# A first norm and modulation streamed tile by tile, norms in halves, and the index's queries ahead of its key

## Chip, cores, metric

One core of a Trainium2 chip runs the kernel. The metric is the device time of one execution in microseconds (us).

## What is computed

A transformer of two like layers and a third block on 512 tokens with 1024 features, in f32. Each layer adds to x a first FFN, a token mixer and a second FFN, each with a norm in front. Shift, scale and gate come from a vector c through a large matrix ("modulation"):

```python
c_act = jax.nn.silu(c)
for l in range(DEPTH):
    mod = c_act @ ada_w[l] + ada_b[l]
    sh1, sc1, g1, sh2, sc2, g2, sh3, sc3, g3 = jnp.split(mod, N_MOD, axis=-1)
    h = modulate(rms_norm(x, norm_ffn1[l]), sh1, sc1)
    x = x + 0.5 * g1[:, None, :] * swiglu(h, ffn1_w_in[l], ffn1_w_out[l])
    h = modulate(rms_norm(x, norm_mix[l]), sh2, sc2)
    x = x + g2[:, None, :] * token_mix(h, cos, sin, mix_w_in[l], ...)
    h = modulate(rms_norm(x, norm_ffn2[l]), sh3, sc3)
    x = x + 0.5 * g3[:, None, :] * swiglu(h, ffn2_w_in[l], ffn2_w_out[l])
```

The mixer picks for each token the best keys by an index (four queries of 64 features, one key, one weight per query), and attends to them; a gated spatial unit is computed beside that. The third block has no modulation, its own mixer, and a norm between it and the layers (the "bridge").

## The kernel before

x lies in SBUF as eight tiles of 128 features x 512 tokens (k or d counts them). Each f32 product is made of three matmuls (`pe_3`, L301 to L303): high x high, low x high, high x low. Weights come in units of 256 output columns (UNIT is 2048 elements a partition, HALF 1024). A unit passes four hands, with two buffers each: SP loads it into `wraw`, ACT rounds it to the high part `wH` (`act_high`, L278), DVE (`dve_low`, L271) or POOL (`pool_low`, L256) subtracts to get `wL`, PE multiplies. A unit of FFN input has two tiles of eight tiles of features, 48 matmuls. Counting semaphores (`full`, `high`, `low`, `mm`) order this; each engine runs its own list in the order written.

**Start.** `setup_block` is a block of its own, ended by a barrier. SP loads positions, constants, c, x whole, biases and four big pieces (`mod_big`) of the modulation matrix. DVE computes the angles, adds the squares that ACT makes, then multiplies sixteen pieces of 128x1024 by c with a sum (`mod_sum`, L911), for shift and scale of the first FFN. The main block then sums over partitions on PE, and applies the norm.

**Norms.** `Norm` spreads over the end of the stage before. With each tile of x updated by DVE (`dve_update`), ACT squares it and DVE adds it to `acc`; the last tile stays by itself in `sq`. PE makes column sums of `acc` (L380) and of the last square (L385), then four filler matmuls (`keep_warm`, L296). DVE forms the variance in two steps (L395, L398), ACT the root (L405), DVE a reciprocal and a Newton step (`newton`, L527 to L533). PE spreads the result over partitions (L411), again with fillers. Then for each tile DVE makes `m_t` (L423), ACT its high part hH (L450), DVE its low part hL (L430), and PE can use the tile. `act_squares` has a flag `early`: for norms ahead of a mixer ACT prepares the next unit before the root. Ahead of a mixer and of a layer's second FFN, DVE does a low part between `dve_rsqrt` and `dve_apply`.

**Mixer.** Unit 0 holds the index's key (doubled) and its weights, unit 1 the queries. `pe_index` weaves a tile of unit 0 with the first of unit 1 and adds the second; then come transposes of the weights, the value rows of the spatial unit (units 2 and 3), and the index's logits, from which DVE selects keys.

## Time and profile before

| | us |
|---|---|
| median of 3 runs | 2948.46 (2945.52 to 2949.88) |
| the profiled execution | 2947.29 |
| its span, first to last instruction | 2945.8 |
| PE busy | 2868.1 |
| DVE busy | 1556.5 |
| ACT busy | 856.0 |

The profile is of one execution. Its page gives sums and shares; the timeline tells when one thing started and what its engine had waited for; the windows give the busy time, the granted clock of TensorE (1.00 is 2.4 GHz, 0.50 is 1.2 GHz) and the DMA rate of a stretch.

### The profile page before, as it was taken

To read this page: it belongs to the slowest core of one execution; us is meant where nothing else is said; L and a number is where in the kernel's file an instruction comes from. 1 tells how busy PE (TensorE), PEld (TensorE's weight loads), DVE (VectorE), ACT (ScalarE), POOL (GpSimd) and SP (SyncE) were. 2 spreads that over 40 slices of the span, in tenths; PEclk is the share of its full clock that TensorE was granted. 3 is DMA by queue.
4 is the path that set the end of the run, shared out by engine and by line. 5 is a ranking of instruction groups with operands and counts; after the bars stand their busy time and mean duration, and the time that the engine had idled before them with its cause. 6 is when DMAs were issued, how large, how long until landed. Compare 5 with 4: busy or idle time off the path is not lost.

```text
span 2945.8 us, 35856 instructions
## 1 busy us (share of the span) xinstructions
PE 2868.1 (97%) x13856; PEld 2366.4 (80%) x13856; DVE 1556.5 (53%) x2207; ACT 856.0 (29%) x974; POOL 246.9 (8%) x109
## 2 busy tenths in 40 slices
PE   4999999999999999999999999999999999999999
PEld 3888878878888788887887788888888878788887
DVE  6644657866533466355786663355333456653232
ACT  3221233342212232122334321243212244432121
POOL 1000005510000000000361000000000013100000
PEclk9999999999999999999999999999999999999999
DMA  5543533225522255253221453232322221123222
GB/s 228 195 176 119 191 126 99 69 72 181 197 73 105 94 179 192 101 206 140 83 68 65 165 197 116 102 122 72 114 86 88 105 86 43 58 100 126 73 93 79
DMA packets 61627, 352.27 MB, mean 120 GB/s; under 512 B 7634, under 2 KB 8018, under 8 KB 34004
## 3 DMA queue, kind: packets, MB, share of 16 engines
q1 hardware_dynamic: 60436, 348.95, 33.1%
q10 hardware_dynamic: 1088, 1.97, 0.4%
q8 instruction: 62, 1.02, 0.1%
q14 instruction: 41, 0.34, 0.0%
HBM read 346.83 MB, written 2.10 MB: 118 GB/s over the span
## 4 chain that ended last, share of the span: by engine, by line
PE 88%; DVE 6%; DVEq 2%; issue 1%; ACT 1%; DMA 0%; SPq 0%; ACTq 0%; POOLq 0%
PE bank L301 28%; PE bank L302 28%; PE bank L303 28%; DVE m_m L1395 2%; DVEq L1394 1%; PE bank L992 1%; PE bank L309 1%; PE bank L969 1%; PE bank L978 0%; DVE m_masks L1405 0%; DVE m_masks L1403 0%; DVE m_masks L1410 0%; DVE m_hL L430 0%; DVE m_x L1061 0%; DVE m_masks L1397 0%
## 5 line engine op out<-in xcount | busy, mean ns | idle before, releaser
L301 PE MATMUL bank<-m_hH,m_wH 128*128 128x512 f32 x2464 | 968.0, 393 | 15.0 <-DVE m_hL L430 12.2
L303 PE MATMUL bank<-m_hH,m_wL 128*128 128x512 f32 x2464 | 961.3, 390 | 0.0
L302 PE MATMUL bank<-m_hL,m_wH 128*128 128x512 f32 x2464 | 961.0, 390 | 0.0
L271 DVE TENSOR_TENSOR m_wL<-m_wraw,m_wH 128x2048 fp32r<-128x2048 f32 (+2 forms) x188 | 468.9, 2494 | 591.9 <-ACT m_wH L278 591.9
L278 ACT ACTIVATE m_wH<-m_wraw 128x2048 fp32r<-128x2048 f32 (+3 forms) x238 | 465.3, 1955 | 917.3 <-PE bank L303 916.2
L301 PEld LDWEIGHTS bank<-m_hH,m_wH 128*128 128x128 f32 x2464 | 464.0, 188 | 118.3 <-issue 20.7
L303 PEld LDWEIGHTS bank<-m_hH,m_wL 128*128 128x128 f32 x2464 | 463.7, 188 | 96.9
L302 PEld LDWEIGHTS bank<-m_hL,m_wH 128*128 128x128 f32 x2464 | 464.2, 188 | 94.5 <-issue 0.2
L301 PE MATMUL bank<-m_guH,m_wH 128*128 128x512 f32 x1248 | 491.6, 394 | 3.2 <-DVE m_x L1061 2.8
L303 PE MATMUL bank<-m_guH,m_wL 128*128 128x512 f32 x1248 | 485.9, 389 | 0.0
L302 PE MATMUL bank<-m_guL,m_wH 128*128 128x512 f32 x1248 | 485.8, 389 | 0.0
L301 PEld LDWEIGHTS bank<-m_guH,m_wH 128*128 128x128 f32 x1248 | 234.2, 188 | 61.1 <-issue 9.8
L303 PEld LDWEIGHTS bank<-m_guH,m_wL 128*128 128x128 f32 x1248 | 234.2, 188 | 49.1
L302 PEld LDWEIGHTS bank<-m_guL,m_wH 128*128 128x128 f32 x1248 | 234.3, 188 | 46.4
L589 ACT ACTIVATE m_sg<-bank 128x512 f32<-128x512 f32 x132 | 78.7, 599 | 424.1 <-PE bank L303 423.7
L911 DVE CUSTOM_DVE_ANT_0 m_mod_w<-m_mod_w,m_c 128x1024 f32<-128x1024 f32 x144 | 171.2, 1223 | 24.3 <-DMA m_mod_w<-in_ada_w 10.9
L622 DVE TENSOR_TENSOR m_gut<-m_sg,bank 128x512 f32<-128x512 f32 x132 | 90.8, 688 | 156.2 <-PE bank L303 152.7
L869 DVE SCALAR_TENSOR_TENSOR m_x<-bank,m_gate,m_x 128x512 f32<-128x512 f32 x56 | 41.8, 749 | 179.9 <-PE bank L303 179.2
L256 POOL TENSOR_TENSOR m_wL<-m_wraw,m_wH 128x1024 fp32r<-128x1024 f32 (+1 forms) x32 | 95.1, 2974 | 276.6 <-ACT m_wH L278 276.6
L626 DVE TENSOR_TENSOR m_guL<-m_gut,m_guH 128x512 f32 (+1 forms) x132 | 91.4, 693 | 16.8 <-issue 1.2
L869 DVE SCALAR_TENSOR_TENSOR m_x<-bank,m_x 128x512 f32<-128x512 f32 x40 | 27.6, 691 | 135.6 <-PE bank L303 135.3
L1986 POOL MEMSET m_other<- 128x1024 f32 x2 | 1.9, 952 | 1117.3 <-DVE m_wL L271 1117.3
(262 smaller groups left out, 2094.6 us busy)
## 6 DMA issues: line engine op xcount, KB each, us to landing
m_wraw<-in_ffn_in SPq DMA_DIRECT2D x132, 1024.0 KB, 4.8
m_mod_w<-in_ada_w SPq DMA_DIRECT2D x144, 512.0 KB, 4.5
m_wraw<-in_ffn_out_a SPq DMA_DIRECT2D x24, 1536.0 KB, 7.9
m_wraw<-in_mix SPq DMA_DIRECT2D x32, 1024.0 KB, 4.7
m_wraw<-in_ffn_out_b SPq DMA_DIRECT2D x24, 1280.0 KB, 5.7
m_wraw<-in_mix SPq DMA_DIRECT2D x24, 512.0 KB, 3.4
m_mod_big<-in_ada_w SPq DMA_DIRECT2D x4, 2048.0 KB, 17.7
m_x<-in_x SPq DMA_DIRECT2D x1, 2048.0 KB, 9.2
```

Source lines behind the costliest of these rows:

```text
L256: nc.gpsimd.tensor_tensor(m.wL[:, j, 0:size], m.wraw[:, j, 0:size], f(m.wH[:, j, 0:size]), ALU.subtract)\
L271: nc.vector.tensor_tensor(m.wL[:, j, 0:size], m.wraw[:, j, 0:size], f(m.wH[:, j, 0:size]), ALU.subtract).then_inc(s.low, 1)
L278: nc.scalar.activation(m.wH[:, j, 0:size], m.wraw[:, j, 0:size], ACT.Copy).then_inc(s.high, 1)
L301: nc.tensor.matmul(out, a[0], b[0], start=first, stop=False)
L302: nc.tensor.matmul(out, a[0], b[1], start=False, stop=False)
L303: return nc.tensor.matmul(out, a[1], b[0], start=False, stop=last)
L589: nc.scalar.activation(m.sg[:, j], m.bank[j][:], ACT.Silu).then_inc(s.silu, 1)
L622: nc.vector.tensor_tensor(m.gut[:, j], m.sg[:, j], m.bank[2 + j][:], ALU.mult).then_inc(s.ufree, 1)
L626: nc.vector.tensor_tensor(m.guL[:, tile + j], m.gut[:, j], f(m.guH[:, tile + j]), ALU.subtract).then_inc(s.gu, 1)
L869: nc.vector.scalar_tensor_tensor(out=m.x[:, d], in0=m.bank[4 + d % 4][:], scalar=gate(d), in1=m.x[:, d], op0=ALU.mult, op1=ALU.add).then_i ...
L911: return nc.vector.tensor_tensor_reduce(out=w, in0=w, in1=m.c[:], scale=1.0, scalar=0.0, op0=ALU.mult, op1=ALU.add, accum_out=m.red[:, k:k ...
L1395: nc.vector.max(m.m8[:], score[i])
```

## The change

- `setup_block` is replaced by a class `Start` in the main block. Modulation pieces of 128x1024 for tile k come in eight slots, in order of k, woven with loads of x in two halves and the first two units. DVE multiplies the pieces of a tile just before it makes that tile's `m_t`; ACT makes the tile's factor. All eight squares are kept (`sq8`), and PE sums each by itself; sixteen fillers stand before the spread and ten behind it. POOL makes no low part there any more.
- The first FFN's first two units are woven (`pe_woven`): per tile k all four output tiles, twelve matmuls, then three fillers.
- Every later norm handles its last tile in halves of 256 tokens: update, square and column sums. `newton` takes its reciprocal of the variance instead of the root.
- The flag `early` goes: ACT makes the root before the next unit. Ahead of a mixer DVE's low parts come after the apply.
- Ahead of the second FFNs (both layers and the third block) DVE's low part is split (`dve_low_half`): one half between the two steps of the variance, one after Newton.
- In the mixer unit 0 is now the queries; the key is half a unit, loaded as 512-byte rows; the transposes move behind the rows of unit 2, and ACT's two copies of the key wait for them.

```diff
+def dve_low_half(dve, nc, m, s, u, j, e):
+    at = slice(e * HALF, (e + 1) * HALF)
+    dve.wait_ge(s.high, u + 1)
+    one = nc.vector.tensor_tensor(m.wL[:, j, at], m.wraw[:, j, at], f(m.wH[:, j, at]), ALU.subtract)
+    if e == 1:
+        one.then_inc(s.low, 1)
...
+    def halves(self, d):
+        w = self.tokens
+        return [slice(0, w)] if d < KD - 1 else [slice(0, w // 2), slice(w // 2, w)]
...
+            if self.q is not None and tt % (tiles // 2) == 0:
+                pe.wait_ge(s.sq, self.SQUARES * self.q + KD + tt // (tiles // 2))
             mm = nc.tensor.matmul(m.bank[self.banks[1]][:, tt:tt + 1], m.sq[:, 1, tt * P:(tt + 1) * P], m.one, start=True, stop=True)
...
+            between()
         dve.wait_ge(s.ss, 2 * self.n + 2)
...
+    dve.drain()
+    nc.vector.reciprocal(t, v)
+    dve.drain()
     dve.wait_ge(roots, count)
-    nc.vector.reciprocal(r, r)
+    nc.vector.tensor_tensor(t, r, t, ALU.mult)
     dve.drain()
-    nc.vector.scalar_tensor_tensor(out=t, in0=r, scalar=-0.5, in1=r, op0=ALU.mult, op1=ALU.mult)
+    nc.vector.scalar_tensor_tensor(out=v, in0=t, scalar=-0.5, in1=r, op0=ALU.mult, op1=ALU.mult)
     dve.drain()
-    nc.vector.tensor_tensor(t, t, v, ALU.mult)
-    dve.drain()
-    return nc.vector.scalar_tensor_tensor(out=r, in0=t, scalar=1.5, in1=r, op0=ALU.add, op1=ALU.mult)
+    return nc.vector.scalar_tensor_tensor(out=r, in0=v, scalar=1.5, in1=t, op0=ALU.add, op1=ALU.mult)
...
+    def pe_woven(self, pe, nc, m, s, u, f, waits):
+        pe.wait_ge(s.silu, f + 2)
+        pe.wait_ge(s.ufree, f + 2)
+        for k in range(KD):
+            waits(k)
+            for e in range(2):
+                if k == 0:
+                    pe.wait_ge(s.low, u + e + 3)
+                for j in range(2):
+                    at = k * COLS + j * P
+                    w = m.wH[:, e, at:at + P], m.wL[:, e, at:at + P]
+                    mm = pe_3(nc, m.bank[2 * e + j][:], w, (m.hH[:, k], m.hL[:, k]), k == 0, k == KD - 1)
+                    if k == KD - 1:
+                        mm.then_inc(s.mm, 1)
+            keep_warm(nc, m, 5, 3 if k < KD - 1 else 0)
...
         for q in range(OUT_UNITS):
-            size = UNIT_B if q < OUT_UNITS - 2 else self.ahead
...
+def dve_update_tile(nc, m, s, d, gate, after):
+    parts = after.halves(d) if after else [slice(0, T)]
+    for e, at in enumerate(parts):
+        nc.vector.scalar_tensor_tensor(out=m.x[:, d, at], in0=m.bank[4 + d % 4][:, at], scalar=gate(d), in1=m.x[:, d, at],
+                                       op0=ALU.mult, op1=ALU.add).then_inc(s.y if e == len(parts) - 1 else s.half, 1)
...
         self.pe_index(pe, nc, m, s, proj)
-        pe.wait_ge(s.ev, 2)
+        rows(2)
+        pe.wait_ge(s.ev, 4)
         at = slice(HD, HD + IDX_HEADS)
         for tt in range(TT):
             mm = nc.tensor.transpose(m.bank[7][:, tt * IDX_HEADS:(tt + 1) * IDX_HEADS], m.ix[at, 2, tt * P:(tt + 1) * P],
                                      m.ident[at, at])
         mm.then_inc(s.wt, 1)
-        rows(2)
...
     def pe_index(self, pe, nc, m, s, proj):
-        pe.wait_ge(s.low, self.u0 + 3)
+        proj.pe_tiles(pe, nc, s, 0, lambda k: proj.pe_first(pe, s, k))
         pe.wait_ge(s.low, self.u0 + 4)
-        def tile(k, slot, at, bank, done):
-            lo = k * COLS + at
-            mm = pe_3(nc, m.bank[bank][:], (m.wH[:, slot, lo:lo + P], m.wL[:, slot, lo:lo + P]), proj.h(k),
-                      k == 0, k == KD - 1)
-            if k == KD - 1:
-                mm.then_inc(s.mm, done)
         for k in range(KD):
-            proj.pe_first(pe, s, k)
-            tile(k, 0, HD, 0, 2)
-            tile(k, 1, 0, 2, 1)
-        for k in range(KD):
-            tile(k, 1, P, 3, 1)
+            at = slice(k * P, (k + 1) * P)
+            mm = pe_3(nc, m.bank[2][:], (m.wH[:, 1, at], m.wL[:, 1, at]), proj.h(k), k == 0, k == KD - 1)
+        mm.then_inc(s.mm, 2)
...
-        act.wait_ge(s.mm, 4 + 2 * u0 + 2)
-        nc.scalar.activation(m.ix[:, 2], m.bank[0][:], ACT.Copy).then_inc(s.ev, 2)
-        act_next(act, nc, m, s, u0, UNIT)
-        cols(1, m.ix, 0)
+        cols(0, m.ix, 0)
+        act.wait_ge(s.mm, 4 + 2 * u0 + 4)
+        nc.scalar.activation(m.ix[:, 2], m.bank[2][:], ACT.Copy).then_inc(s.ev, 2)
+        act_next(act, nc, m, s, u0 + 1, UNIT)
         act.wait_ge(s.ev, 4)
         act.wait_ge(s.clear, 1)
         queue_swap(act, m.other, m.ix, 3, s.swap[0])
         act.wait_ge(s.rope, 1)
+        act.wait_ge(s.wt, 1)
         act.dma_start(f(m.ixH[HD:P, 2]), f(m.ixH[0:HD, 2])).then_inc(s.dup, 16)
...
     after.act_square(act, nc, m, s, 2 * q + 1)
-    if after.early:
-        act_next(act, nc, m, s, u, size)
     if q == OUT_UNITS - 1 and after.n is not None:
         after.act_sqrt(act, nc, m, s)
-    if not after.early:
-        act_next(act, nc, m, s, u, size)
+    act_next(act, nc, m, s, u, size)
...
+class Start:
...
+    def sp(self, sp, s):
+        m, a = self.m, self.a
+        def pieces(k):
+            for e, chunk in enumerate((N_MOD - 1, N_MOD - 2)):
+                n = 2 * k + e
+                if n >= START_SLOTS:
+                    sp.wait_ge(self.taken, n - START_SLOTS + 1)
+                sp.dma_start(m.mod_big[:, n % START_SLOTS], a["ada_w"][LAYERS - 1, chunk, k]).then_inc(self.big[n % START_SLOTS], 16)
+        def unit(j):
+            sp.wait_ge(s.low, j + 1)
+            sp.dma_start(m.wraw[:, j, 0:UNIT], a["ffn_in"][j]).then_inc(s.full[j], 16)
+        sp.dma_start(m.c[:], a["c"].partition_broadcast(P)).then_inc(self.c, 16)
+        sp.dma_start(m.mod_b[:, LAYERS - 1], a["ada_b"][LAYERS - 1]).then_inc(self.bias, 16)
+        sp.dma_start(m.gains[:, 0], a["gains"][0]).then_inc(self.bias, 16)
+        sp.dma_start(m.cst[:], a["constants"]).then_inc(self.ld, 16)
+        pieces(0)
+        sp.dma_start(m.pos[:], a["positions"].partition_broadcast(P)).then_inc(self.pos, 16)
+        pieces(1)
+        for j in range(2):
+            sp.dma_start(m.x[:, 4 * j:4 * j + 4], a["x"][:, 4 * j:4 * j + 4]).then_inc(self.x[j], 16)
+        pieces(2)
+        unit(0)
+        unit(1)
+        for k in range(3, KD):
+            pieces(k)
...
+    def act(self, act, s, norm, hH, shift):
+        nc, m = self.nc, self.m
+        act.wait_ge(self.c, 16)
+        nc.scalar.activation(m.c[:], m.c[:], ACT.Silu).then_inc(self.sil, 1)
+        self.act_factors(act, 0)
+        self.act_factors(act, 1)
+        for d in range(KD):
+            if d % 4 == 0:
+                act.wait_ge(self.x[d // 4], 16)
+            nc.scalar.activation(m.sq8[:, d], m.x[:, d], ACT.Square).then_inc(self.sq, 1)
+        act_high(act, nc, m, s, 0, 0, 0, UNIT)
+        self.act_factors(act, 2)
+        norm.act_sqrt(act, nc, m, s)
+        act_high(act, nc, m, s, 1, 1, 0, UNIT)
+        for k in range(KD):
+            if k > 2:
+                self.act_factors(act, k)
+            norm.act_tile(act, nc, m, s, k, hH, shift)
+        act.wait_ge(self.ms, 1)
+        act.wait_ge(self.ang, 1)
+        nc.scalar.activation(m.sin[:], m.sin[:], ACT.Sin)
+        nc.scalar.activation(m.cos[:], m.cos[:], ACT.Sin, scale=-1.0, bias=m.halfpi[:])
...
+    def dve_pieces(self, dve, k):
+        nc, m = self.nc, self.m
+        b = m.mod_b[:, LAYERS - 1]
+        sums = ((0.0, m.red[:, k:k + 1]), (b[:, (N_MOD - 2) * KD + k:(N_MOD - 2) * KD + k + 1], m.mod[:, k:k + 1]))
+        for e, (begin, to) in enumerate(sums):
+            n = 2 * k + e
+            w = m.mod_big[:, n % START_SLOTS]
+            dve.wait_ge(self.big[n % START_SLOTS], 16 * (n // START_SLOTS + 1))
+            nc.vector.tensor_tensor_reduce(out=w, in0=w, in1=m.c[:], scale=1.0, scalar=begin, op0=ALU.mult, op1=ALU.add,
+                                           accum_out=to).then_inc(self.taken, 1)
+        dve.drain()
...
+        def row(k):
+            dve.wait_ge(self.factors, k + 1)
+            norm.dve_scale(dve, nc, m, s, k, scale)
+        low = lambda k: norm.dve_low(dve, nc, m, s, k, hL(k), hH(k), shift)
+        self.dve_pieces(dve, 0)
+        self.dve_pieces(dve, 1)
+        self.dve_angles(dve)
+        self.dve_pieces(dve, 2)
+        norm.dve_rsqrt(dve, nc, m, s)
+        dve_low(dve, nc, m, s, 0, 0, UNIT)
+        row(0)
+        row(1)
+        low(0)
+        row(2)
+        low(1)
+        dve_low(dve, nc, m, s, 1, 1, UNIT)
+        low(2)
+        for k in range(3, KD):
+            self.dve_pieces(dve, k)
+            row(k)
+            if k > 3:
+                low(k - 1)
+        low(KD - 1)
...
+        for d in range(KD):
+            pe.wait_ge(self.sq, d + 1)
+            for tt in range(TT):
+                mm = nc.tensor.matmul(sums[:, tt:tt + 1], m.sq8[:, d, tt * P:(tt + 1) * P], m.one, start=False,
+                                      stop=d == KD - 1 and tt == TT - 1)
+        mm.then_inc(s.ss, 2)
+        keep_warm(nc, m, norm.warm_bank, norm.warm[1])
+        norm.pe_spread(pe, nc, m, s)
...
-        self.norms = [Norm(n, n - 1 if l else None, n, y0=y - KD), Norm(n + 1, n, n + 1, y0=y + KD, early=True),
-                      Norm(n + 2, n + 1, n + 2, y0=y + 3 * KD)]
-        self.ffn1 = Ffn(2 * l, u + L_FFN1, y, self.norms[0], self.norms[1], UNIT)
+        self.start = None if l else Start(nc, m, a)
+        self.norms = [Norm(n, n - 1, n, y0=y - KD, seam=n - 1) if l else FirstNorm(0, None, 0, warm=(0, 16, 10)),
+                      Norm(n + 1, n, n + 1, y0=y + KD, seam=n),
+                      Norm(n + 2, n + 1, n + 2, y0=y + 3 * KD, seam=n + 1)]
+        self.ffn1 = Ffn(2 * l, u + L_FFN1, y, self.norms[0], self.norms[1], UNIT, second=HALF, start=not l)
...
+        sp_unit(sp, m, s, a["mix"][l, 1], u + L_MIX, UNIT)
+        sp.wait_ge(s.low, u + L_MIX + 2)
+        sp.dma_start(m.wraw[:, 1, 0:HALF].rearrange("p (k c) -> p k c", k=KD),
+                     a["mix"][l, 0].rearrange("p (k c) -> p k c", k=KD)[:, :, HD:HD + P]).then_inc(s.full[1], 16)
...
+            self.norms[0].dve_rsqrt(dve, nc, m, s)
+            self.norms[0].dve_apply(dve, nc, m, s, hH, hL, scale, self.shift(0), u + L_FFN1 + 1)
         self.ffn1.dve(dve, nc, m, s, gate, self.mod1, half_gate=2, then=lambda: self.dve_scale_of(dve, 1))
         self.norms[1].dve_rsqrt(dve, nc, m, s)
-        dve_low(dve, nc, m, s, u + L_MIX + 1, 1, UNIT)
-        self.norms[1].dve_apply(dve, nc, m, s, hH, hL, scale, self.shift(3), u + L_MIX + 2)
+        self.norms[1].dve_apply(dve, nc, m, s, hH, hL, scale, self.shift(3))
+        dve_low(dve, nc, m, s, u + L_MIX + 1, 1, HALF)
+        dve_low(dve, nc, m, s, u + L_MIX + 2, 0, UNIT)
         self.mix.dve(dve, nc, m, s, lambda d: m.mod[:, 5 * KD + d:5 * KD + d + 1])
         self.dve_scale_of(dve, 2)
-        self.norms[2].dve_rsqrt(dve, nc, m, s)
+        low = lambda e: dve_low_half(dve, nc, m, s, u + L_FFN2, 0, e)
         dve.wait_ge(s.low, u + L_FFN2 + 2)
-        dve_low(dve, nc, m, s, u + L_FFN2, 0, UNIT)
+        self.norms[2].dve_rsqrt(dve, nc, m, s, lambda: low(0))
...
```

## Rows read from the trace of the kernel before

**Rows 1.** The page, part 1, busy time of each engine.

```profile
PE 2868.1 (97%) x13856; PEld 2366.4 (80%) x13856; DVE 1556.5 (53%) x2207; ACT 856.0 (29%) x974; POOL 246.9 (8%) x109
```

**Rows 2.** Timeline 0 to 62: start us, us, engine, line, what, idle before.

```profile
5.00 0.42 DVE L1892 CAST m_ang<-m_pos 128x512 f32<-128x512 int32 x1
...
9.88 0.69 DVE L1906 SCALAR_TENSOR_TENSOR m_turn<-m_ang 128x512 f32<-128x512 f32 x1
...
17.80 1.23 DVE L911 CUSTOM_DVE_ANT_0 m_mod_big<-m_mod_big,m_c 128x1024 f32<-128x1024 f32 x1
...
37.59 1.84 PE L380 MATMUL bank<-m_ones,m_acc 128*128 128x1 f32 x8 [37.59 <-PEq L1870]
...
41.00 2.05 PE L296 MATMUL bank<-m_warm 128*128 128x512 f32 x4
...
44.03 9.49 POOL L256 TENSOR_TENSOR m_wL<-m_wraw,m_wH 128x2048 fp32r<-128x2048 f32 x2 [43.51 <-ACT m_wH L278]
...
44.34 1.17 PE L296 MATMUL bank<-m_warm 128*128 128x512 f32 x4
...
49.71 4.36 DVE L430 SCALAR_TENSOR_TENSOR m_hL<-m_t,m_mod,m_hH 128x512 fp32r<-128x512 f32 x1
...
60.13 0.39 PE L301 MATMUL bank<-m_hH,m_wH 128*128 128x512 f32 x1
...
60.81 0.39 PE L301 MATMUL bank<-m_hH,m_wH 128*128 128x512 f32 x1
```

**Rows 3.** Windows: stretch, length, busy PE, PEld, DVE, ACT, POOL, clock, DMA share, GB/s.

```profile
2.00:4.00 2.00, 0.00 (x0) 0.00 (x0) 0.00 (x0) 0.09 (x1) 0.00 (x0) 1.00 0.63 219
...
24.00:26.00 2.00, 0.00 (x0) 0.00 (x0) 2.00 (x5) 0.00 (x0) 0.00 (x0) 1.00 1.02 408
...
57.00:58.00 1.00, 1.00 (x4) 0.81 (x3) 1.00 (x3) 0.59 (x1) 0.00 (x0) 0.53 0.90 352
```

**Rows 4.** Timeline 1017 to 1031, a plain seam.

```profile
1019.09 0.75 DVE L869 SCALAR_TENSOR_TENSOR m_x<-bank,m_gate,m_x 128x512 f32<-128x512 f32 x1 [4.59 <-PE bank L303]
...
1019.88 0.63 ACT L362 ACTIVATE m_sq<-m_x 128x512 f32<-128x512 f32 x1 [6.17 <-DVE m_x L869]
...
1020.52 1.28 ACT L405 ACT_TABLE_LOAD   x1
...
1020.56 1.05 PE L385 MATMUL bank<-m_ones,m_sq 128*128 128x1 f32 x8 [0.72 <-ACT m_sq L362]
...
1021.84 0.20 ACT L405 ACTIVATE m_nr<-m_nv 128x4 f32<-128x4 f32 x1
...
1022.82 0.16 DVE L533 SCALAR_TENSOR_TENSOR m_nr<-m_nt,m_nr 128x4 f32<-128x4 f32 x1
...
1024.23 1.41 DVE L423 SCALAR_TENSOR_TENSOR m_t<-m_x,m_A,bank 128x512 f32<-128x512 f32 x2 [1.25 <-PE bank L411]
...
1026.66 0.47 PE L301 MATMUL bank<-m_hH,m_wH 128*128 128x512 f32 x1 [1.54 <-DVE m_hL L430]
```

**Rows 5.** Timeline 408 to 445, the seam before the first mixer.

```profile
413.93 0.75 DVE L869 SCALAR_TENSOR_TENSOR m_x<-bank,m_gate,m_x 128x512 f32<-128x512 f32 x1 [4.59 <-PE bank L303]
...
415.25 1.89 ACT L278 ACTIVATE m_wH<-m_wraw 128x2048 fp32r<-128x2048 f32 x1
...
421.76 1.41 DVE L423 SCALAR_TENSOR_TENSOR m_t<-m_x,m_A,bank 128x512 f32<-128x512 f32 x2
```

**Rows 6.** Timeline 649 to 664, the seam before the first layer's second FFN.

```profile
651.13 0.75 DVE L869 SCALAR_TENSOR_TENSOR m_x<-bank,m_mod,m_x 128x512 f32<-128x512 f32 x1 [0.52 <-PE bank L303]
...
654.95 2.29 DVE L271 TENSOR_TENSOR m_wL<-m_wraw,m_wH 128x2048 fp32r<-128x2048 f32 x1
...
657.16 1.40 DVE L423 SCALAR_TENSOR_TENSOR m_t<-m_x,m_A,bank 128x512 f32<-128x512 f32 x2
```

**Rows 7.** Timeline 430 to 482, DVE alone, the mixer's first projections.

```profile
431.24 1.62 DVE L430 SCALAR_TENSOR_TENSOR m_hL<-m_t,m_mod,m_hH 128x512 fp32r<-128x512 f32 x2
...
437.20 2.29 DVE L271 TENSOR_TENSOR m_wL<-m_wraw,m_wH 128x2048 fp32r<-128x2048 f32 x1 [4.34 <-ACT m_wH L278]
```

268 lines of the change are left out of this document (134 added, 134 removed).

## The prediction

> **What bounds the kernel now.** I began with the page's busy times [rows 1]: PE 2868.1 of 2945.8 us. A kernel with PE at 97% can be shortened in the places where PE waits or does filler only, so I looked at those alone: the first 60 us, and the eight norms between stages ("seams"), where nothing of the next stage can start before the norm of x is known.
>
> The start, in the timeline [rows 2]: the sum over tokens begins on PE at 37.59, the first real matmul comes after 49, and then the stream stutters. To have one number I take the virtual start of a full-rate stream: the matmul at 60.13 is the 25th real one (the first of the fifth feature tile, six to a tile), spacing at full rate is 0.227 us (three from 60.13 to 60.81), so the stream as good as began at 60.13 - 24 x 0.227 = **54.7 us**. What holds it there is DVE: angles from 5.0 to 10.6, six additions of squares, then sixteen modulation pieces of 1.15 us from 17.8 to 37.1, after which come the norm and two low parts on POOL (9.49 us). While POOL runs, DVE's hL of 0.74 us took 4.36.
>
> The seams: at an ordinary one [rows 4] the last update of x starts at U = 1019.09 and the first matmul of the next stage at 1026.66: 7.57 us. The chain is update 0.75, square 0.63, then two ways side by side (column sums 1.05 on PE and the variance on DVE; the table load 1.28 on ACT), which both end at U+2.7; square root at U+2.75; Newton steps to U+3.89; spread over partitions; m_t at U+5.14; first matmul 2.43 later. At the seam before a mixer [rows 5] the first m_t is at U+7.83, because ACT does a 1.89 us high part before the table load, and DVE a low part before m_t. At the seam before a second FFN [rows 6] it is at U+6.03: DVE's low part of 2.29 us lies in front.
>
> **The start, part by part.** The barrier and the setup block go; modulation is woven with the first two units, one tile of features k at a time. I walk through it with durations of rows 2 and rates of rows 3 (from about 2.9 us on, 408 GB/s: 1.28 us for a 512 KB piece). Megabytes in queue order: c 0.52, small ones 0.18, pieces 0 1.05, positions 0.26, pieces 1 1.05, x 2.10, pieces 2 1.05, two units 2.10, pieces 3 to 7 5.24. So the first half of x lands at 2.9 + 4.11/0.408 = 13.0, the second at 15.6, pieces 2 at 18.1, unit 1 at 23.2, pieces 7 at 36.1. DVE: pieces 0 and 1 as they land (to 11.7), angles 5.6 us to 17.3, pieces 2 to 19.6. None of that is the bound: ACT squares are 0.63 at most [rows 4], done by 18.1, but each of the eight tiles now has its own column sums on PE. Sixteen instructions of that kind went by between 37.59 and 41.00, 1.70 for eight (busy 1.84), against a busy time of 1.05 in a warm seam [rows 4]. Eight tiles from 13.6 on: 13.6 + 8 x 1.70 = **27.2**. I take the slow price, since the same instructions at 37.6 did not speed up and the filler behind them at 41.00 still took 2.05 for four, 0.43 apart; at 44.34 four took 1.17. The fast price gives 21.
>
> Then sixteen filler matmuls, queued ahead of the spread on PE; the DVE/ACT root needs only 1.4 us and waits behind them. Half at 0.43, half at 0.23: 5.2 us, to 32.4; spread 1.2: first m_t at R = 33.6. DVE's order from R: two m_t, hL0 at R+2.25, m_t 2, hL1, low of unit 1 (2.29, [rows 6]) at R+6.0, hL2 R+6.8, then for k = 3 to 7 two pieces, one m_t, one hL: 2 x 1.15 + 0.73 + 0.74 + 0.1 = 3.9 each; the last hL at R+26.1. PE: twelve matmuls a tile (2.73) plus three fillers (0.68) is 3.4, so DVE paces it to k = 6, and PE ends at about R+31.4 = 65.0. The second unit's part of k = 0 waits for the low at R+6.0: 2.4 us of idle PE.
>
> The woven pair has a price of its own. Both wH buffers come free only at its end. Behind it unit 2 needs its high (ACT, after two Silus: ends 1.2 after the pair) and its low (2.29), so PE stands 3.5 us; before, this lay under the other unit's 10.9 us. The stream goes on at 68.5. The two units are 96 matmuls, 21.8 us: virtual start 46.7. Two holes of 2.4 and 3.5 us: in the one behind the filler of 44.34, which ended at 45.5, the granted clock fell to 1.2 GHz, and it was still there for most of the stretch 57 to 58 [rows 3], some 3.6 us after the last stutter of the stream. One such fall costs half of 3.6, 1.8 us; I count one. **Virtual start 48.5, gain 6.2 us.** From below: a fall in both holes, unit 2's load late (SP's issues for pieces 7 wait for pieces 3 to be taken, at R+8, and unit 2's load is queued behind; about 50 us, so in time), DVE 10% dearer: gain 2. From above, warm sums: gain 12. POOL's lows are gone, and with them the stalls of hL; ACT's sines follow the last tile (1.28 + 1.2) and end before the first Silu is due at 63; if that cover is gone, they cost up to 1.
>
> **The seams.** Halves of the last tile: update of a half is about 0.16 + 0.30 (0.16 is an operation of four columns, the last Newton step of [rows 4]), so the second half ends at U+0.87, its square (0.4) at U+1.31 in place of 1.42. The table load follows it: root at U+2.64 in place of 2.75. The half columns bring the variance 0.5 us earlier, but that is not what ends last any more: next late is the table load. Gain 0.11, bounds -0.1 (two more fixed costs) and +0.5. Newton: the reciprocal now lies under the root, and one of four steps leaves the chain, which from the root's start to the end of the last step takes 1.14: 0.25. So 0.36 at three plain seams (two norms, the bridge; the bridge, limited by sixteen instructions of column sums, as much): **1.1 us**. The Trainium skill (ScalarE: Activation LUTs, What ACT_TABLE_LOAD costs) puts a change of table at about 2.66 us, load and drain; here the root starts 0.04 us after a load of 1.28, so the measurement decides, and by the page's figure no seam would be as short as it is.
>
> Before the mixers (two seams): ACT goes straight to the root, and DVE's low moves behind the apply. They become plain: m_t at 5.14 - 0.36 = U+4.78 in place of 7.83, **3.05 each, 6.1**. A cold clock in the spread, as it ran here before, would take back 0.9. The low moved away is that of the key, half a unit, 1.2 us at the end of the apply, which lasts from 421.76 to 432.86 [rows 5, 7]: 11.1 + 1.2 = 12.3 after the first m_t; PE wants it after 48 matmuls, 2.4 + 10.9 = 13.3. Hidden by 1.0. Unit 2 of the mixer follows: its high now comes after two evictions instead of one, so its low starts at about 437.8 by the old times in place of 437.20 [rows 7] and ends at 440.1; PE wants it at 440.6 (72 matmuls after 424.2, which is 2.43 after 421.76). Hidden by 0.5; without that cover it costs what is missing. ACT's wait for the transposes, now behind the first value rows, holds the two copies of the key (and queued behind them the Gelu evictions) by some 0.3 us, of 11 to spare. The key's load, now in 512-byte rows, is issued a whole unit ahead of need. The count of matmuls is the same.
>
> Before the second FFNs (three seams [rows 6]): half of the low (1.2) is put between the two variance steps, the other half after Newton. The variance then comes at U+2.96 instead of 2.72, its hole being half a us too small; Newton ends U+3.9, second half to 5.1, m_t at U+5.15 in place of 6.03: 0.9; the one of the second part has no scale step in front, 1.0. **2.8 us.** The low half waits for the unit's high, done a unit earlier.
>
> **Sum.** 6.2 + 1.1 + 6.1 + 2.8 = 16.2, less 0.7 for a cold spread in some seams: **15.5 us**. The profiled execution took 2947.29 (span 2945.8 and 1.5 around it); I subtract from the median shown, 2948.46, which lies 1.2 above it and in the middle of its three runs: **2933 us**.
>
> **Rivals.**
> A, warm sums. If the clock rises during the eight groups of sums, they keep up with ACT and end near 21 to 22, R comes 6 us earlier, and the gain is 21 to 22: 2927. For it: continuous work for 14 us where the old sums lasted 3.4. Against it: those 3.4 us changed nothing. 0.17.
> B, the stream's restart is dearer: two falls of the clock, the hole behind the pair longer than 3.5 us because gates and modulation pairs crowd DVE. The start gives 2 and the seams 8.5: 2938. 0.15.
> C, the other side: the woven pair never gets warm, since it has a hole or filler at every tile. At 0.427 each matmul (the cold spacing of rows 2) a tile takes 5.1 + 1.3; from R+2.3, with the wait at R+6.0, that ends at 87, the hole and the rise bring the stream to 92.7, virtual start 70.9: 16.2 later than now, less 9.4 of the seams: 2955. It decides only if PE stays at 1.2 GHz for the whole pair; if half of it, the kernel is still faster. Against it: the old stream, once without a hole, was warm by 58 [rows 3], and from k = 3 on the new one is nearly dense. The Trainium skill (TensorE: Matmul & The Clock Gate, HAM oscillation) tells of kernels whose every K tile starts cold since it waits for its transfer; by that rule this would be the outcome. 0.05.
> D, the start does not shorten at all, its DMAs or DVE's pieces being slower than walked, and the seams give 9: 2939 to 2942. 0.06.
> E, the mixers' long DVE chain meets POOL once more (4.36 instead of 0.74 us, as at 49.71) in each layer: 2940. 0.03.
>
> **How the numbers follow.** Forecast 0.54 with its own range 2928 to 2936. About 0.2% (5.9 us, so 2942.6) is what a measurement can tell. All but C and a part of D, E and B's tail are faster by more: faster 0.90, same 0.06, slower 0.04. The range takes in A and B: 2924 to 2940.
>
> **What would show it.** Right: sums on PE from 13.6 to 27, filler of sixteen before the spread, m_t near 33.6, a hole of 2 to 2.5 us within k = 0 and one of 3 to 4 us after the 96th matmul; m_t at U+4.8 in the plain seams and those before the mixers, U+5.0 to 5.2 before the second FFNs; the table load ending last; no new wait of PE for the first units of a mixer. Wrong: sums of less than 1.1 us a tile (A), spacing of 0.43 beyond k = 2 (C), a wait of PE for the low of the key or of mixer unit 2.

## The result and the profile after

The changed kernel takes 2944.27 us (median of 12 runs, 2943.01 to 2947.12), the kernel before 2948.38 (12 runs, 2945.18 to 2950.82): ratio 0.9985, 95% interval 0.9978 to 0.9992. That is a gain of 4.1 us where 15.5 were forecast, outside the range. The profiled execution took 2943.44, its span is 2941.7 against 2945.8, again 4.1, so this trace can be used to find the missing 11 us.

The page's busy line, beside [rows 1]:

```profile
PE 2890.5 (98%) x13945; PEld 2386.0 (81%) x13945; DVE 1547.3 (53%) x2210; ACT 859.9 (29%) x993; POOL 237.5 (8%) x107
```

PE is busy 22 us longer in a span 4 us shorter, as it runs more sums and fillers; busy time says nothing here. The start in the timeline, beside [rows 2]:

```profile
15.72 2.19 ACT L1966 ACTIVATE m_sq<-m_x 128x512 f32<-128x512 f32 x4 [2.10 <-DMA m_x<-in_x]
...
30.08 5.52 PE L305 MATMUL bank<-m_warm 128*128 128x512 f32 x16
...
35.44 1.05 PE L432 MATMUL bank<-m_cst,m_nr 128*128 128x128 f32 x8
...
36.62 1.41 DVE L444 SCALAR_TENSOR_TENSOR m_t<-m_x,m_A,bank 128x512 f32<-128x512 f32 x2 [3.02 <-PE bank L432]
...
42.49 0.51 PE L310 MATMUL bank<-m_hH,m_wH 128*128 128x512 f32 x1 [1.69 <-DVE m_wL L280]
...
61.23 1.62 DVE L451 SCALAR_TENSOR_TENSOR m_hL<-m_t,m_mod,m_hH 128x512 fp32r<-128x512 f32 x2
...
66.57 1.28 ACT L647 ACT_TABLE_LOAD   x1 [1.95 <-PE bank L312]
67.87 1.08 ACT L647 ACTIVATE m_sg<-bank 128x512 f32<-128x512 f32 x2
...
70.78 2.29 DVE L280 TENSOR_TENSOR m_wL<-m_wraw,m_wH 128x2048 fp32r<-128x2048 f32 x1 [7.93 <-ACT m_wH L287]
...
73.13 0.80 PE L310 MATMUL bank<-m_hH,m_wH 128*128 128x512 f32 x1 [4.63 <-DVE m_wL L280]
...
80.27 0.39 PE L310 MATMUL bank<-m_hH,m_wH 128*128 128x512 f32 x1
```

To be read: x is squared from 15.72 (forecast 13.0), and the first norm's m_t comes at R = 36.62 (33.6). From 42.49 on no PE row of the pair has idle time in front of it; the pair ends where the idle time before 73.13 begins, at 68.50. Then PE stands 4.63 us, and the matmul at 80.27 is the 22nd behind the pair. By the prediction's own measure the full-rate stream began at 80.27 - (96 + 21) x 0.227 = 53.7; in the kernel before it was 54.7, and 48.5 was forecast.

Windows of the same trace (columns as in [rows 3]):

```profile
2.00:4.00 2.00, 0.00 (x0) 0.00 (x0) 0.00 (x0) 0.16 (x1) 0.00 (x0) 1.00 0.88 278
4.00:6.00 2.00, 0.00 (x0) 0.00 (x0) 0.17 (x1) 1.06 (x1) 0.00 (x0) 1.00 0.91 262
6.00:8.00 2.00, 0.59 (x2) 0.50 (x2) 0.45 (x2) 0.00 (x0) 0.00 (x0) 1.00 0.99 333
8.00:10.00 2.00, 0.00 (x0) 0.00 (x0) 2.00 (x3) 0.39 (x1) 0.00 (x0) 1.00 0.94 227
10.00:12.00 2.00, 0.00 (x0) 0.00 (x0) 0.25 (x3) 0.00 (x0) 0.00 (x0) 1.00 1.05 427
...
70.00:72.00 2.00, 0.00 (x0) 0.00 (x0) 1.22 (x1) 2.00 (x2) 0.00 (x0) 0.77 0.03 8
...
76.00:78.00 2.00, 2.00 (x7) 1.54 (x6) 2.00 (x4) 0.00 (x0) 0.00 (x0) 0.52 0.00 0
```

The DMAs move 227 to 333 GB/s up to 10 us, not the 408 of [rows 3], and the clock is at 1.2 GHz from the hole behind the pair until about 77.9.

The first layer's seam before its second FFN and then a plain seam, timeline, beside [rows 6] and [rows 4]:

```profile
649.88 0.16 DVE L414 TENSOR_SCALAR m_nt<-bank 128x4 f32<-128x4 f32 x1 [0.54 <-issue]
...
650.12 1.23 DVE L271 TENSOR_TENSOR m_wL<-m_wraw,m_wH 128x1024 fp32r<-128x1024 f32 x1
651.26 0.15 DVE L419 SCALAR_TENSOR_TENSOR m_nv<-bank,m_nt 128x4 f32<-128x4 f32 x1
651.45 0.20 ACT L426 ACTIVATE m_nr<-m_nv 128x4 f32<-128x4 f32 x1 [0.62 <-DVE m_nv L419]
...
652.45 2.08 PE L432 MATMUL bank<-m_cst,m_nr 128*128 128x128 f32 x8 [1.17 <-DVE m_nr L571]
...
654.57 1.41 DVE L444 SCALAR_TENSOR_TENSOR m_t<-m_x,m_A,bank 128x512 f32<-128x512 f32 x2 [1.03 <-PE bank L432]
...
657.00 0.77 PE L310 MATMUL bank<-m_hH,m_wH 128*128 128x512 f32 x1 [0.77 <-DVE m_hL L451]
657.57 0.63 PE L311 MATMUL bank<-m_hL,m_wH 128*128 128x512 f32 x1
...
1018.50 0.88 DVE L925 SCALAR_TENSOR_TENSOR m_x<-bank,m_gate,m_x 128x256 f32<-128x256 f32 x2 [4.59 <-PE bank L312]
...
1019.84 1.28 ACT L426 ACT_TABLE_LOAD   x1
...
1021.13 0.20 ACT L426 ACTIVATE m_nr<-m_nv 128x4 f32<-128x4 f32 x1
...
1023.27 1.41 DVE L444 SCALAR_TENSOR_TENSOR m_t<-m_x,m_A,bank 128x512 f32<-128x512 f32 x2 [1.25 <-PE bank L432]
```

The plain seam does what was forecast: the load still ends last, the root is at U+2.63, m_t at U+4.77. The other one doesn't (U = 648.20). The low half delays the variance and with it the root to U+3.25. The spread is cold: it takes 2.08 us, where a warm one takes 1.16. m_t is at U+6.37 instead of U+5.15, and the stage behind runs its first matmuls 0.43 apart or more (657.00, 657.57).

**Where the time went.** The lead is how much earlier than before the same point is reached (U before minus U after). At the eight seams, in order of time, m_t is read as in [rows 4]. The gain of a seam is how much earlier after U the next stage's first matmul starts, which is within 0.02 us of what m_t gains:

| seam | m_t after U: before, after | gain of the seam | lead at U |
|---|---|---|---|
| before mixer, layer 1 | 7.83, 5.70 | 2.13 | 0.83 |
| before 2nd FFN, layer 1 | 6.03, 6.37 | -0.34 | 2.93 |
| plain | 5.14, 4.77 | 0.37 | 0.59 |
| before mixer, layer 2 | 7.83, 5.69 | 2.13 | 0.76 |
| before 2nd FFN, layer 2 | 6.03, 6.04 | -0.02 | 2.93 |
| bridge | 7.24, 6.99 | 0.23 | 4.19 |
| plain, third block | 5.07, 4.64 | 0.43 | 4.44 |
| before 2nd FFN, third block | 5.99, 5.60 | 0.38 | 3.45 |

So the start gained 1.0, the seams 5.3, and 2.2 were lost within stages whose work is the same. Three stages make most of that up: -2.0 in the second FFN of layer 1 (2.59 behind its seam, 0.59 at the next), +1.3 in the second FFN of layer 2 (where the kernel before ran 3.4 us of the stream at 1.2 GHz, from 1631 to 1635), and -1.4 in the third block's mixer. In the first of them the clock was low for ten microseconds:

```profile
651.00:652.00 1.00, 0.28 (x2) 0.00 (x0) 0.76 (x5) 0.55 (x2) 0.00 (x0) 0.68 0.00 0
...
661.00:662.00 1.00, 1.00 (x5) 0.82 (x4) 1.00 (x2) 0.49 (x1) 0.00 (x0) 0.70 0.00 0
```

Windows of 1 us laid over every seam give the stretches at 1.2 GHz; 1 minus the clock, summed over the windows of a stretch and doubled, is its length: 3.4, 6.8 or 10.2 us. Here it lasted 10.2 us, where the kernel before had 3.4.

### The profile page after: what moved, and what is told of

The parts are those of the page before. It is cut to its first block, busy times and chain, and to the rows that moved or that the text cites. A ratio compares the mean times of both kernels' runs of the same rounds, so it can differ in the third digit from the quotient of the medians.

```text
span 2941.7 us, 36064 instructions
## 1 busy us (share of the span) xinstructions
PE 2890.5 (98%) x13945; PEld 2386.0 (81%) x13945; DVE 1547.3 (53%) x2210; ACT 859.9 (29%) x993; POOL 237.5 (8%) x107
## 3 DMA queue, kind: packets, MB, share of 16 engines
q8 instruction: 63, 1.03, 0.1%
## 4 chain that ended last, share of the span: by engine, by line
PE 89%; DVE 6%; DVEq 2%; issue 1%; ACT 1%; DMA 0%; SPq 0%; ACTq 0%
PE bank L310 28%; PE bank L311 28%; PE bank L312 28%; DVE m_m L1451 2%; DVEq L1450 1%; PE bank L1057 1%; PE bank L318 1%; PE bank L1034 1%; PE bank L432 0%; PE bank L2066 0%; PE bank L1043 0%; DVE m_masks L1461 0%; DVE m_masks L1459 0%; DVE m_masks L1453 0%; DVE m_mod_big L2016 0%
## 5 line engine op out<-in xcount | busy, mean ns | idle before, releaser
L280 DVE TENSOR_TENSOR m_wL<-m_wraw,m_wH 128x2048 fp32r<-128x2048 f32 (+3 forms) x187 | 464.5, 2484 | 590.7 <-ACT m_wH L287 590.7
L925 DVE SCALAR_TENSOR_TENSOR m_x<-bank,m_gate,m_x 128x512 f32<-128x512 f32 (+1 forms) x68 | 48.3, 718 | 194.5 <-PE bank L312 193.7
L256 POOL TENSOR_TENSOR m_wL<-m_wraw,m_wH 128x1024 fp32r<-128x1024 f32 (+1 forms) x30 | 85.7, 2856 | 234.4 <-ACT m_wH L287 234.4
L925 DVE SCALAR_TENSOR_TENSOR m_x<-bank,m_x 128x512 f32<-128x512 f32 (+1 forms) x42 | 27.8, 666 | 135.6 <-PE bank L312 135.3
```

Of the source, the lines that this page charges most:

```text
L256: nc.gpsimd.tensor_tensor(m.wL[:, j, 0:size], m.wraw[:, j, 0:size], f(m.wH[:, j, 0:size]), ALU.subtract)\
L280: nc.vector.tensor_tensor(m.wL[:, j, 0:size], m.wraw[:, j, 0:size], f(m.wH[:, j, 0:size]), ALU.subtract).then_inc(s.low, 1)
L925: nc.vector.scalar_tensor_tensor(out=m.x[:, d, at], in0=m.bank[4 + d % 4][:, at], scalar=gate(d), in1=m.x[:, d, at], op0=ALU.mult, op1=ALU ...
```

## Experiments

**The seams alone.** The old `setup_block`, the old order of the first two units and POOL's low part, with all new norms and mixers:

```diff
-        self.start = None if l else Start(nc, m, a)
+        self.start = None
-      ... FirstNorm(0, None, 0, warm=(0, 16, 10))
+      ... Norm(0, None, 0, y0=-KD)
+    setup_block(nc, m, a)
```

> The changed kernel with the old setup block and the old first units; the seams, the mixer's order and Newton are the new ones. Theory T (the traces of both kernels, laid side by side, put about 1 us of the gain in the start and 5.3 in the seams, of which falls of the clock elsewhere take some back): 4 to 6 us below the kernel before, and at the first real matmul of the first FFN within 0.5 us of it. Rival (the seams bring nothing, the gain is in the start): no difference from before, and the lead of the changed kernel gone.

2943.33 us (10 runs, 2942.39 to 2947.16), ratio 0.9983 [0.9973, 0.9992]: what the whole change gives, within the intervals. Seam gains 2.14, -0.03, 0.36, 2.12, -0.02, 0.24, 0.43, 0.38, the same but for one. Its profile too has the clock low for 10.2 us from 653.0, behind the split low. The new start is worth about nothing by these medians, and the loss in layer 1 does not come from it. One expectation was missed: the first real matmul came 0.94 us later than in the kernel before (50.21 for 49.27), though the start is the same code. A difference of 1 us between two starts is thus no more than what two profiles of one start can differ by, and that holds for the 1.0 above.

**Warm sums.** Rival A put to the test: fillers in front of the sums.

```diff
+        keep_warm(nc, m, norm.warm_bank, 20)
         for d in range(KD):
+            keep_warm(nc, m, norm.warm_bank, 1)
             pe.wait_ge(self.sq, d + 1)
```

> The changed kernel with twenty filler matmuls on PE ahead of the first column sums and one ahead of each of the eight groups. Theory T (the sums of the start run at 1.2 GHz, which makes 1.73 us a tile): with fillers a tile takes 0.93 + 0.23, the sums end near 25.6 instead of 30.1, the sixteen fillers take 3.7 instead of 5.4, the first m_t comes 5 to 6 us earlier, and the first stage keeps 4 to 6 of them. Rival 1 (the sums are slow by themselves, whatever the clock): 1.73 + 0.23 a tile, everything 2 us later. Rival 2 (the sums are not what DVE waits for): the sums end earlier and m_t does not.

Timeline of this kernel, PE, then two of its windows:

```profile
16.17 1.05 PE L2068 MATMUL bank<-m_ones,m_sq 128*128 128x1 f32 x8 [2.65 <-ACT m_sq L1966]
...
19.50 1.70 PE L2068 MATMUL bank<-m_ones,m_sq 128*128 128x1 f32 x8
...
39.53 1.41 DVE L444 SCALAR_TENSOR_TENSOR m_t<-m_x,m_A,bank 128x512 f32<-128x512 f32 x2 [4.28 <-PE bank L432]
```

```profile
17.00:18.00 1.00, 1.00 (x8) 0.96 (x7) 0.87 (x2) 0.69 (x3) 0.00 (x0) 0.72 1.01 414
...
24.00:26.00 2.00, 2.00 (x10) 1.90 (x10) 0.00 (x0) 1.98 (x3) 0.00 (x0) 0.50 0.99 401
```

PE stood 2.65 us between the twenty fillers and the sums, since x was not there. The first tile's sums are warm (1.05). Then the clock falls at 17.4, and it stays low for 20.5 us, through all other sums and most of the sixteen fillers, with PE busy without a break. So one filler of 512 columns a tile between the one-column sums (each with its own load of weights) did not bring the clock back. Whether the sums would have stayed warm without the 2.65 us of idle time in front is open, as every start here has such an idle time. m_t came 2.9 us later than in the changed kernel. My theory that fillers would keep the sums warm fell; that cold sums are this stage's state, as I had taken it, stands. One run: 2944.27 us.

**Not woven.** The first two units one after the other, six fillers between tiles, and unit 1's low part behind the last tile:

```diff
-        (self.pe_woven if self.start else self.pe_group)(pe, nc, m, s, self.u0, self.f0, first)
+        def first(k):
+            if self.start and k:
+                keep_warm(nc, m, 5, 6)
+            pe.wait_ge(s.hl, 8 * a + k + 1)
+        self.pe_group(pe, nc, m, s, self.u0, self.f0, first)
```

> The changed kernel with the first two units one after the other instead of woven (six fillers between two tiles of features), and the low part of unit 1 after the last tile. Theory T (weaving sets both weight buffers free at once, which costs the hole of 4.8 us behind the pair and the fall of the clock in it): no hole behind the pair, the stream at full rate from the second unit on, the first mixer's seam 2 to 3 us earlier than in the changed kernel. Rival (the hole is paid anyway, since then the tiles of unit 0 leave PE idle three quarters of the time and the clock falls there): the same or up to 3 us later.

There is no hole behind the pair and no fall of the clock before 416.8, but 0.8 to 0.9 us of waiting at each of four tiles, in the timeline of PE:

```profile
48.62 0.50 PE L310 MATMUL bank<-m_hH,m_wH 128*128 128x512 f32 x1 [0.76 <-DVE m_hL L451]
```

The 118th real matmul starts at 80.25 (80.27 in the changed kernel), and the lead at the first seam is 0.96, against 0.83: weaving saves and costs the same. Only here does DVE's 3.9 us a tile hold PE up; in the woven pair PE never waited for a tile from 42.49 on, since twelve matmuls and three fillers a tile filled its time. The one run took 2942.36; at the seam in layer 1 the clock was low for 3.4 us this time, and the 2 us stayed.

**Table load.** The sines moved behind the squares, Silu's table loaded ahead of the pair's end, and the first pair of Silus taken out of the loop so that no load stands before it:

```diff
         for d in range(KD):
             ... ACT.Square).then_inc(self.sq, 1)
+        (the two Sin activations)
...
-        (the two Sin activations)
+        nc.scalar.activation(m.first[:], m.zero[:], ACT.Silu)
```

> The changed kernel with the sines right behind the squares (ACT idle there, its table still the first one), a Silu of one column behind the last tile, and the first pair of Silus outside the loop, so that no table load lies between the last matmul of the pair and the Silu. Theory T (the load of 1.28 us behind the wait is part of the hole): hole 3.5 instead of 4.8 us, restart 1.3 us earlier relative to the pair's end. The clock may still fall. Rival (the hole is set by something else, unit 2's arrival or DVE): the hole stays 4.8.

Timeline of this kernel:

```profile
66.42 1.28 ACT L647 ACTIVATE m_sg<-bank 128x512 f32<-128x512 f32 x2 [2.88 <-PE bank L312]
69.53 2.29 DVE L280 TENSOR_TENSOR m_wL<-m_wraw,m_wH 128x2048 fp32r<-128x2048 f32 x1 [6.72 <-ACT m_wH L287]
...
71.88 0.80 PE L310 MATMUL bank<-m_hH,m_wH 128*128 128x512 f32 x1 [3.46 <-DVE m_wL L280]
```

With no table load the hole is 3.46 us, the 3.5 of the forecast; the load alone made the rest. The clock was low for 3.4 us instead of 6.8, so the lead at the first seam is 2.94, 2.1 more for 1.2 us less hole (1.6 more than in a second profile of the changed kernel, below). One run, 2942.03; the low clock of 10.2 us in layer 1 was there again.

**x first.** x queued right behind c:

```diff
         sp.dma_start(m.c[:], a["c"].partition_broadcast(P)).then_inc(self.c, 16)
+        (the two loads of x)
         sp.dma_start(m.mod_b[:, LAYERS - 1] ...
...
-        (the two loads of x, behind pieces 1)
```

ACT squares before it makes the first factors.

> The two loads of x are queued right behind c, ahead of all modulation pieces, and ACT squares them before it makes the first factors. Theory 'x comes late': with 2.6 MB ahead of its end in place of 4.6, at the rates read in the changed kernel (278, 262, 333 GB/s up to 8 us) the first half lands near 7.5 us in place of 15.7, eight groups of sums of 1.73 end near 21.5, m_t of tile 0 comes near 28 in place of 36.62, unless DVE (pieces 0, 1 and the angles, done near 20) holds it. The first norm's row of work stays the same length; the virtual start of the stream comes 7 to 8.5 us earlier (near 45.5), and the seam before the first mixer too. Rival 'the woven pair is held by its pieces and units': then the first m_t comes early, but the last hL stays near 62.8 since pieces 3 to 7 do not come earlier, and the gain at the first seam is under 3 us. Rival 'sums bind by PE alone': squares at 7.5 but m_t no more than 3 us earlier.

Timeline of this kernel:

```profile
8.04 2.19 ACT L1964 ACTIVATE m_sq<-m_x 128x512 f32<-128x512 f32 x4 [1.54 <-DMA m_x<-in_x]
...
11.93 13.79 PE L2066 MATMUL bank<-m_ones,m_sq 128*128 128x1 f32 x64
...
32.32 1.41 DVE L444 SCALAR_TENSOR_TENSOR m_t<-m_x,m_A,bank 128x512 f32<-128x512 f32 x2 [1.50 <-PE bank L432]
...
68.78 0.79 PE L310 MATMUL bank<-m_hH,m_wH 128*128 128x512 f32 x1 [4.62 <-DVE m_wL L280]
```

x came at 8.04 as expected, but the sums began at 11.93: PE's zeroing of the bank waited for DVE's copy of the filler tile, and that for constants now queued behind x. The rest follows at a distance of 4.3 us: m_t 36.62 to 32.32, restart 73.13 to 68.78, lead at the first seam 5.17 for 0.83. Both rivals (a gain under 3 us, m_t at most 3 us earlier) fell: what sets the start is when x is there and the row of sums begins. One run, 2940.78.

**Seam fillers.** Six fillers behind the sums and eight behind the spread, in place of four and four, in all later norms:

```diff
-    ... warm=(0, 4, 4), warm_bank=2, banks=(6, 5, 7)):
+    ... warm=(0, 6, 8), warm_bank=2, banks=(6, 5, 7)):
```

> All later norms get six fillers behind the column sums and eight behind the spread in place of four and four. Theory 'the clock falls in the seam because PE idles in it': with the idle stretches filled, the spread takes 1.16 us instead of 2.08 in the seams before mixers and second FFNs (0.9 earlier m_t in up to five seams), and the stretch at half clock after the first layer's second-FFN seam (651 to 662 in the changed kernel) shrinks or goes, worth 2 us: leads larger by up to 6 us in all. Rival 'the fall comes on a beat of its own, whatever stands in the seam': spreads stay at 2.08 in most seams, and extra fillers cost up to 0.5 us a seam where they are still running when hL is ready: leads equal or 1 to 3 us smaller.

Timeline of PE in this kernel, the same seam (U = 647.62):

```profile
651.87 1.16 PE L432 MATMUL bank<-m_cst,m_nr 128*128 128x128 f32 x8 [0.71 <-DVE m_nr L571]
...
655.50 0.47 PE L310 MATMUL bank<-m_hH,m_wH 128*128 128x512 f32 x1 [0.62 <-DVE m_hL L451]
```

DVE's order is that of the changed kernel, only the fillers differ, and at this seam (and its like in layer 2) there is no fall at all: PE's idle times are 0.71 and 0.62 instead of 1.17 and 0.77, m_t comes at U+5.44 instead of U+6.37, and the 2 us of the stage behind are there. The spread is warm here (1.16), and also in layer 2, where m_t comes at U+5.12. At the bridge the larger number did harm: the seam lost 1.96 instead of gaining 0.23. Part of that is the clock, as the bridge lost 0.81 with four fillers too in a second profile of the changed kernel. The rest is that the six fillers, then cold, still ran when Newton ended at 2002.23, so the spread began at 2003.33. Before the mixers nothing changed (2.14 each). One run, 2939.54. Both theories had a part: the long fall went, and the spreads before the mixers stayed cold.

**The low part whole again**, between Newton and the apply, as a single run and then in nine:

```diff
-        low = lambda e: dve_low_half(dve, nc, m, s, u + L_FFN2, 0, e)
         dve.wait_ge(s.low, u + L_FFN2 + 2)
-        self.norms[2].dve_rsqrt(dve, nc, m, s, lambda: low(0))
-        low(1)
+        self.norms[2].dve_rsqrt(dve, nc, m, s)
+        dve_low(dve, nc, m, s, u + L_FFN2, 0, UNIT)
```

> Only the split of the low part ahead of the three second FFNs is undone: DVE makes it whole between Newton and the apply. If the split is worth what was priced (0.9 each), m_t comes at U+5.7 to 6.0 in place of U+5.15. If the low half between the two steps of the variance only delays the root and the rest of the clock's fall takes the gain, as the changed kernel showed (m_t at U+6.37, 6.04 and 5.60), then here m_t comes at U+5.6 to 6.0 in all three, the root at U+2.64 instead of 3.25 and 2.92, and the whole is within 1 us of the changed kernel.

> The kernel with the whole low part, now timed against the kernel before. The one look gave 2939.87, 4.4 us under the median of the changed kernel. If the split low part is what made the clock's fall three times as long in the first layer's second FFN, and started a further one in the third block's mixer, the median is 2940 to 2941 and the profile again shows no more than 3.4 us at half clock at that seam. If that look was a lucky one, the median is 2942.5 to 2944 and the long stretch is back.

Timeline of the second of these:

```profile
650.73 0.20 ACT L426 ACTIVATE m_nr<-m_nv 128x4 f32<-128x4 f32 x1
...
651.65 2.07 PE L432 MATMUL bank<-m_cst,m_nr 128*128 128x128 f32 x8 [0.49 <-DVE m_nr L571]
...
653.77 1.41 DVE L444 SCALAR_TENSOR_TENSOR m_t<-m_x,m_A,bank 128x512 f32<-128x512 f32 x2
...
656.20 0.47 PE L310 MATMUL bank<-m_hH,m_wH 128*128 128x512 f32 x1 [0.87 <-DVE m_hL L451]
656.51 0.39 PE L311 MATMUL bank<-m_hL,m_wH 128*128 128x512 f32 x1
```

U is 648.09 here. The root is back at U+2.64, m_t at U+5.68, the clock is low for 3.4 us, and the first matmuls run at full rate. Nine runs: 2941.15 (2939.65 to 2945.65), ratio 0.9978 [0.9968, 0.9988]; the single run gave 2939.87. Against their own runs of before the changed kernel gains 4.1 us and this one 6.9 (2948.05 less 2941.15). The two intervals overlap a little, so the 2.8 us rest on the two traces as much: in both the seam gains 0.35 to 0.37 and no lead is lost behind it (3.14 and 3.39, then 3.18 and 3.41 at the next U). I had expected the single run within 1 us of the changed kernel; it was 4.4 us below. In nine runs 2940 to 2941 was expected if the split makes the long stretch, 2942.5 or more if the single run was lucky; the median lies at the edge of the first. The split, priced at a gain of 2.8, cost about as much.

**The same kernel again**, nothing altered:

> The changed kernel once more, with nothing altered. If the falls of the clock are set by the kernel's own work, they are where they were: 70.9 to 77.7, 415.9 to 419.2, 651.3 to 661.7, 2416.5 to 2419.8. If they come at chance phases, one or more of them has another length (3.4, 6.8 or 10.2 us) or is missing, and leads at the seams differ by 1.7 us from one profile to the next.

2944.76. The low clock of 10.2 us at 651 and of 6.8 us at 70.9 is there again, the same in both profiles of this kernel. Others are not fixed: at 2002 and 2415 it was low for 6.8 us this time (3.4 in the first profile), at 2475 not at all, and the lead is 1.33 instead of 0.83 at the first seam and 1.83 instead of 3.45 at the last. Single profiles of one kernel differ by 1.7 us and more from that alone. The same shows in the third block's mixer. There PE stands 3.04 us in every kernel for the gates' sigmoid. In the profile of the kernel before no fall of the clock goes with it, in that of the changed kernel one does. The first row is of the kernel before, the second of the changed kernel:

```profile
2421.46 4.53 PE L1531 MATMUL bank<-m_xb,m_gatew 128*128 128x512 f32 x10 [3.04 <-ACT m_rg L1568]
```

```profile
2416.59 5.95 PE L1587 MATMUL bank<-m_xb,m_gatew 128*128 128x512 f32 x10 [3.04 <-ACT m_rg L1624]
```

It is the same hole, and 1.4 us dearer. Of all thirteen profiles three had no fall there, six had 3.4 us and four 6.8; the whole low part had none in its first profile and 3.4 us in the second, so the split does not decide it.

**Together.** Table, x first, seam fillers and the whole low part; then the same without the seam fillers:

> Four edits together: x ahead of the pieces, the sines behind the squares and Silu's table loaded ahead of the first pair, six and eight fillers in the later norms, the low part ahead of the second FFNs whole again. Beside the changed kernel: 4.0 us at the start from x (seen alone as a lead of 5.2 in place of 0.8 to 1.3 at the seam before the first mixer), 2.1 from the table, 2 from the first layer's second FFN with no long stretch at half clock, and up to 1.4 from the missing fall in the third block's mixer. If these add up: 2944.3 - 9.5 = 2934.5 to 2936. Rival 'falls move elsewhere': each change of phase brings another stretch at half clock, and the sum is 2937 to 2940, no better than the fillers or the low part alone.

> The four edits together without the additional fillers in the seams (four and four stay). The fillers cost 2 us at the bridge in their own run (first matmul at U+11.6 in place of 9.6 before) and gave 0.5 in seams before second FFNs over the whole low part (0.58 and 0.90 in place of 0.37 each). If the whole low part alone keeps the long fall away, this kernel is equal to the one with all four edits or up to 1.5 us faster: 2934 to 2936. If fillers are needed for that once the start has moved, the long fall returns and it is 2 to 3 us slower.

| kernel | median, runs | ratio to before |
|---|---|---|
| changed kernel | 2944.27, 12 | 0.9985 [0.9978, 0.9992] |
| seams alone | 2943.33, 10 | 0.9983 [0.9973, 0.9992] |
| whole low | 2941.15, 9 | 0.9978 [0.9968, 0.9988] |
| four edits | 2937.61, 5 | 0.9956 [0.9942, 0.9969] |
| without seam fillers | 2934.36, 5 | 0.9949 [0.9935, 0.9962] |

The four edits were expected at 2934.5 to 2936 if their gains add up, and at 2937 to 2940 if falls of the clock move elsewhere. 2937.61 lies in the second range, and its profile has falls at 1011.9 and 2367.0, in two plain seams where the changed kernel's has none; they lose 0.87 and 0.50. Without the seam fillers the median came as expected (2934 to 2936), with no long stretch in layer 1, but falls in the same two plain seams are there too (they lose 0.55 and 0.03). This kernel beats both, 13.7 us under the kernel before (2948.05 in the runs beside it), and its interval and the changed kernel's do not meet. From its timeline:

```profile
67.49 0.80 PE L310 MATMUL bank<-m_hH,m_wH 128*128 128x512 f32 x1 [3.46 <-DVE m_wL L280]
```

The stream goes on 5.6 us earlier than in the changed kernel, the lead is 7.39 at the first seam and 12.44 at the last. That is more than the start that was forecast (6.2), reached by two edits that the change did not have. Both edits to the start were seen to work in their own runs, with 4.3 and 2.1 us of lead. In the kernel with all four edits the bridge lost 1.96 again; the intervals of the last two kernels overlap, so they are not ranked for certain.

## Why the prediction was wrong

Of the 15.5 us forecast 11.4 are missing: 5.2 at the start, 0.1 at the plain seams, 1.1 before the mixers, 2.8 before the second FFNs, and 2.2 within stages, for which the forecast had no term.

**The start (6.2 forecast, 1.0 measured).** The walk held in its order, but four terms were too small. They add to the 5.2 us missed:
- Arrival of x: the sums ran from 16.41 instead of 13.6. A tile took 1.73 and the fillers 5.5, nearly as forecast, and R was 3.0 late. The step that failed is 408 GB/s from 2.9 us on; the trace has 227 to 333 up to 10 us. I had read a rate in a stretch with large loads alone and used it where a broadcast, constants and integer positions are mixed in. With x directly behind c it moved 383 GB/s from 4 to 6 us and 418 from 6 to 8; what slows the other order was not separated further.
- The pair: R+31.9 instead of R+31.4, 0.5. The reason given for its length did not hold: DVE was to pace PE to k = 6, and PE did not wait for it once from 42.49 on. What made the pair long was PE's late start into it and its own 3.4 us a tile, 0.7 of them fillers.
- The hole: 4.63 instead of 3.5, 1.1. I placed the sines' load and said that they end before Silu is due, and did not count that Silu must then load its own table again, after PE's last tile. The experiment on the table gave 3.46.
- The clock: 22 matmuls took 7.14 us to the start of the last, 21 x 0.227 would be 4.8, so 2.4 instead of 1.8.

**The plain seams and the bridge (1.1).** Right: 0.37, 0.43 and 0.23, sum 1.03, with the table load ending last. Here too the root starts 1.29 us after the start of its load (1019.84, 1021.13). The Trainium skill (ScalarE: Activation LUTs, What ACT_TABLE_LOAD costs) puts 2.66 us on a change of table; here the measured 1.29 decides.

**Before the mixers (6.1, less the cold spread).** The mechanism was right, at 2.13 each; the missing 0.9 each is the cold spread (2.08 for 1.16), which I had named. I took 0.7 off for it in all, and it was 1.8 here. In three of the experiments' profiles one such spread was warm, and the seam then gained 3.05 to 3.07, the value priced. No wait for the low of the key or of mixer unit 2 appeared.

**Before the second FFNs (2.8).** Wrong: measured were -0.34, -0.02 and 0.38, nothing in sum, and 2.0 more were lost in the stage behind the first, so that the change lost there in all. Two steps failed.

The first is that m_t was taken to wait for DVE's low alone, with a warm spread behind Newton (m_t at U+5.15). Two rows of the kernel before, at the seams in layer 1 and in the third block, and two of the changed kernel in layer 2 (U = 1620.44):

```profile
655.07 1.92 PE L411 MATMUL bank<-m_cst,m_nr 128*128 128x128 f32 x8 [0.38 <-DVE m_nr L533]
...
2578.02 2.08 PE L411 MATMUL bank<-m_cst,m_nr 128*128 128x128 f32 x8
```

```profile
1623.36 0.20 ACT L426 ACTIVATE m_nr<-m_nv 128x4 f32<-128x4 f32 x1 [0.30 <-DVE m_nv L419]
...
1624.37 2.08 PE L432 MATMUL bank<-m_cst,m_nr 128*128 128x128 f32 x8 [0.85 <-DVE m_nr L571]
```

In the kernel before a cold spread lay hidden under the low in two of the three seams: in layer 1 it ended at 656.99 and the low at 657.24, in the third block at 2580.10 with m_t at 2580.14. Taking the low out of the way could by itself save 0.1 us in the one and nothing in the other. In the changed kernel the spread took 2.08 in all three. In layer 2 the root came at U+2.92, and a spread of 2.08 in place of 1.16 is the whole of m_t at U+6.04. With the seam fillers the root came at U+2.92 too, the spread took 1.16, and m_t was at U+5.12, the value priced. So the cold spread took 0.9 us a seam. In layer 1 the late root took 0.3 more, and in the third block a root at U+2.52 gave 0.3 back. Why the clock is low in these seams is shown only so far as that more fillers kept it up in two of the three.

The second is "the variance then comes at U+2.96", in layer 1. The first step of the variance came at U+1.68, behind 0.54 us of nothing but issue, so the low half ended at U+3.15 and the root came at U+3.25, 0.3 us later than in layer 2. I had also priced the delay on DVE's chain alone and not the idle time that it gives PE: before the spread 0.38 us in the kernel before, 0.49 with the whole low, 0.82 to 1.18 in layer 1 with the split. With the split the low clock there was mostly three times as long.

What the runs say of that long stretch: with the split and four fillers six of seven profiles had 10.2 us in layer 1 and one (not woven, with the same 1.17 us of idle time) 3.4. With the whole low none of four had it. With the split and more fillers there was no fall at all. But the same split in layer 2, with 0.83 to 0.85 us of idle time, had 3.4 us in all seven, while in layer 1 two profiles with 0.82 and 0.84 had 10.2. So the split brings the long stretch in layer 1; that it does so by PE's idle time is likely and not shown, and what else decides stays open.

**The rivals.** A did not happen: the sums took 1.73 us a tile in the changed kernel, and fillers did not warm them. B was near in kind (dearer restart) and gave 2938, too low. C did not happen: the pair's matmuls are 0.23 apart from its first tile on. PE waited for nothing between 42.49 and 68.50, so the oscillation rule (the Trainium skill, TensorE: Matmul & The Clock Gate, HAM oscillation), which is about tiles that wait for their transfer, did not decide the pair. D came nearest, a start that gives nothing (here 1.0), but put 9 us on the seams, where 5.3 less 2.2 were left; it had a chance of 0.06. What no case held was a term of the seams turning negative. The range was drawn from start cases alone, with 10.0 us of seams as if sure, though 2.8 of them hung on a warm spread and on a hole of half a microsecond.

## What to carry to other kernels

Before you price work that is moved out of a chain, look for what else ends at almost the same time: here a cold spread of 2.08 us lay under a low part of 2.29. Work put into an engine's gap delays the chain by what it exceeds the gap, and can cost again where it lengthens PE's idle time: read PE's idle time at every such place, and count a longer stretch at 1.2 GHz as a rival. When ACT uses three functions around a stage's end, write out each table load by name and see which one comes after PE's last tile. In a start, put first what every later step waits for: moving the load of x was worth 4.3 us, and weaving the units gave nothing.

## What the runs showed of the hardware that was not expected

- PE's one-column sums did not raise its clock: in the changed kernel 64 of them, 13.8 us without a break, ran cold throughout. In the kernel with warm sums the clock fell at 17.4 us, 1.3 us after an idle time of 2.65 us, and stayed at 1.2 GHz through the other seven tiles with one filler each; it rose at 37.9, in the midst of the large fillers.
- Before the first fall of a trace the clock column says 1.00 though matmuls go at the slow rate: in the changed kernel's sums (1.73 us a tile from 16.4 on, warm is 1.05) it can't be told from the windows, and only the spacing shows it.
- Behind the start, the stretches at 1.2 GHz that ended within the span measured 3.4, 6.8 or 10.2 us in all thirteen profiles. A hole of 3.04 us that is the same in all kernels had one in ten of them and none in three.
